# Reordering a norm, the weight splits and a final scaling in the opening of the second block

**Trace summary.** One profiled execution on the slowest core, in us unless ns is written; L12 is line 12 of the kernel. 1 busy time (PEld: TensorE's weight loads), 2 busy tenths in 40 slices (PEclk: granted clock), 3 DMA queues, 4 the chain that ended last, 5 costly groups with the idle time before them and its releaser, 6 DMA issues.

```text
span 760.5 us, 11499 instructions
## 1 busy us (share of the span) xinstructions
PE 734.5 (97%) x4542; PEld 518.0 (68%) x4542; DVE 410.8 (54%) x739; ACT 307.1 (40%) x547; POOL 29.0 (4%) x42
## 2 busy tenths in 40 slices
PE   7899999999998999999999999989999999999997
PEld 3597786444696344443454347868889999999885
DVE  1594704568856122211221148788768888888443
ACT  2463202556725002001110137735555666666333
POOL 0000021033000000000000000030000000000000
PEclk9999999999999999999999999999999999999999
DMA  9983023789789899999999999005405445495101
GB/s 373 395 334 118 15 97 111 273 319 397 284 335 390 313 427 427 427 419 427 429 429 420 421 429 404 29 0 176 186 1 212 152 190 220 134 418 220 59 0 56
DMA packets 19675, 199.00 MB, mean 262 GB/s; under 512 B 2192, under 2 KB 2704, under 8 KB 4016
## 3 DMA queue, kind: packets, MB, share of 16 engines
q1 hardware_dynamic: 18720, 194.82, 63.8%
q0 software_dynamic: 624, 3.28, 1.0%
q10 hardware_dynamic: 288, 0.30, 0.1%
HBM read 197.34 MB, written 1.05 MB: 261 GB/s over the span
## 4 chain that ended last, share of the span: by engine, by line
PE 80%; DMA 9%; DVE 6%; ACT 2%; issue 1%; SPq 0%; DVEq 0%; ACTq 0%
PE banks L1647 12%; PE banks L1961 8%; PE banks L1196 7%; PE banks L1684 6%; DMA ring<-in_w_up 5%; PE banks L1923 5%; PE banks L1921 5%; PE banks L1917 5%; PE banks L1407 2%; PE banks L1602 2%; DMA ring<-in_w_mod 2%; PE banks L1154 2%; PE banks L1444 2%; PE banks L1222 2%; PE banks L1226 2%; PE banks L1445 2%
## 5 line engine op out<-in xcount | busy, mean ns | idle before, releaser
L2010 DVE TENSOR_TENSOR w_lo<-ring,w_hi 128x1024 fp32r<-128x1024 f32 (+1 forms) x122 | 145.1, 1196 | 72.1 <-ACT w_hi L1070 25.3
L1647 PE MATMUL banks<-ring,att 128*64 128x512 f32 x448 | 113.1, 593 | 2.4 <-DMA ring<-in_w_up 2.4
L1647 PEld LDWEIGHTS banks<-ring,att 128*64 128x64 f32 x448 | 38.8, 137 | 58.3 <-issue 50.5
L769 ACT ACTIVATE w_hi<-ring 128x1024 fp32r<-128x1024 f32 x50 | 51.7, 1052 | 36.7 <-PE banks L1196 22.9
L2405 DVE TENSOR_TENSOR front<-front,banks 128x512 f32<-128x512 f32 x8 | 5.5, 688 | 94.9 <-PE banks L1647 94.9
L1065 ACT ACTIVATE w_hi<-ring 128x1024 fp32r<-128x1024 f32 x44 | 46.0, 1053 | 16.0 <-PE banks L1923 8.1
L1917 PE MATMUL banks<-h_hi,w_hi 128*128 128x256 f32 x320 | 44.9, 283 | 0.0
L1921 PE MATMUL banks<-h_hi,w_lo 128*128 128x256 f32 x320 | 44.9, 283 | 0.0
L1923 PE MATMUL banks<-h_lo,w_hi 128*128 128x256 f32 x320 | 44.9, 283 | 0.0
L1917 PEld LDWEIGHTS banks<-h_hi,w_hi 128*128 128x128 f32 x320 | 41.3, 192 | 0.0
L1923 PEld LDWEIGHTS banks<-h_lo,w_hi 128*128 128x128 f32 x320 | 41.3, 192 | 0.0
(11 more groups left out here) (383 smaller groups left out, 1488.2 us busy)
## 6 DMA issues: line engine op xcount, KB each, us to landing
ring<-in_w_up SPq DMA_DIRECT2D x21, 2048.0 KB, 9.2
ring<-in_w_mod SPq DMA_DIRECT2D x11, 2048.0 KB, 9.7
ring<-in_w_down SPq DMA_DIRECT2D x9, 2048.0 KB, 12.3
ring<-in_w_in SPq DMA_DIRECT2D x8, 2048.0 KB, 18.7
ring<-in_w_gate SPq DMA_DIRECT2D x8, 2048.0 KB, 14.5
ring<-in_w_up SPq DMA_DIRECT2D x12, 1024.0 KB, 7.9
ring<-in_w_down SPq DMA_DIRECT2D x9, 1024.0 KB, 13.8
big<-in_w_down SPq DMA_DIRECT2D x8, 1024.0 KB, 13.9
```

Of the source, the lines that this page charges most:

```text
L769: nc.scalar.activation(chunk_part(w_hi, chunk, c), chunk_src(chunk, c), ACT.Copy).then_inc(chunk_hi[stage], 1)
L1647: last = nc.tensor.matmul(bank[2 + j][CAP * e:CAP * (e + 1), :], xs[:, k, at:at + CAP], gate_or_up(n + e, k, odd), start=(k == (4 if turne ...
L2010: return V.tensor_tensor(dst, src, high.bitcast(F32), ALU.subtract)
```

**Old kernel.**

- median of 3 runs: 763.72 us (762.27 to 765.07)
- profiled execution: 762.27 us, span 760.5 us
- TensorE matmul busy: 734.5 us (97% of the span)
- VectorE busy: 410.8 us (54%)
- ScalarE busy: 307.1 us (40%)
- granted TensorE clock, 465 to 505 us: 1.00
- granted TensorE clock, 505 to 510 us: 0.66
- TensorE busy, 500 to 505 us: 1.58 of 5.00 us
- VectorE busy, 520 to 540 us: 18.43 of 20.00 us

**Reference program.**

```python
def rms_norm(x, g):
    xf = x.astype(jnp.float32)
    y = xf * lax.rsqrt(jnp.mean(xf * xf, axis=-1, keepdims=True) + EPS)
    return (y * g.astype(jnp.float32)).astype(x.dtype)

# end of first_block:  return rmsnorm(x, final_norm_g)
# second_block, 256 tokens of width 1024:
h = rms_norm(x, norm_mix_g[l])
z = h @ w_in[l]
u_a = gelu(z[..., 0:512]); v_a = gelu(z[..., 512:1024])
q_b, k_b, v_b = z[..., 1024:1536], z[..., 1536:2048], z[..., 2048:2560]   # 8 heads of 64
f_logit = z[..., 2560:] + f_bias[l]
out_a = spatial_gating(u_a, v_a, sg_ln_g[l], sg_w[l], sg_b[l])            # layer norm of v_a inside
out_b = forgetting_attention(q_b, k_b, v_b, f_logit)
x = x + concat([out_a, out_b]) @ w_out[l]
x = x + conv_ffn(rms_norm(x, norm_ffn_g[l]), w_up[l], w_conv[l], b_conv[l], w_down[l])
return rms_norm(x, norm_final_g)
```

**Change tried.** On ScalarE the square root of the norm factors now stands ahead of the high parts of chunks 4 to 7, and chunks 6 and 7 follow the evictions of v_a. On VectorE the low parts of chunks 4 to 7 now follow the norm's arithmetic, 5 to 7 also the copy of the spread factors for q and k. The eight multiplications of `xT` move from behind the spatial gating to between the low part of chunk 9 and the end of the layer norm, and read their factor from PSUM bank 7, not from a copy in SBUF; that copy is gone. TensorE therefore waits for them before it writes v 1 over bank 7. In the attention the low parts of chunks 19 to 23 move by one or two steps.

```diff
@@ ScalarE
             square(range(4, KD))
+            prefetch(ACT.Sqrt)
+            act.wait_ge(var, NORM_STEP[2] + 1)
+            nc.scalar.activation(rs[:, 0:4], rs[:, 0:4], ACT.Sqrt).then_inc(std, 1)
...
-            for c in range(4, 8):
+            for c in range(4, 6):
                 split2(c)
-            prefetch(ACT.Sqrt)
-            act.wait_ge(var, NORM_STEP[2] + 1)
-            nc.scalar.activation(rs[:, 0:4], rs[:, 0:4], ACT.Sqrt).then_inc(std, 1)
             prefetch(ACT.Gelu)
             act.wait_ge(inv2, 1)
             out_of_psum2(at2("va", 0))
             out_of_psum2(at2("va", 1))
+            for c in range(6, 8):
+                split2(c)
             out_of_psum2(at2("u", 0))
@@ TensorE
                 if s < 4:
+                    if s == 2:
+                        pe.wait_ge(y_made, KD)
                     product2("v", s // 2, (2 * (s % 2), 2 * (s % 2) + 1))
@@ VectorE
-            chunk_to_lo(1, CHUNK2, 4)
-            chunk_to_lo(1, CHUNK2, 5)
             s12 = bank[NORM_BANK[2]][:, 0:4].rearrange("p (q n) -> p n q", n=2)
             dve.wait_ge(sumsq, SUMMED[2] + 1)
             V.tensor_copy(rstd[:, 0:T], bank[NORM_BANK[2]][:, 0:T]).then_inc(sums_copied, 1)
-            chunk_to_lo(1, CHUNK2, 6)
             dve.wait_ge(sumsq, SUMMED[2] + 2)
...
             V.reciprocal(rs[:, 0:4], rs[:, 0:4]).then_inc(inv2, 1)
-            chunk_to_lo(1, CHUNK2, 7)
-            last_by_token, by_token = rstd[:, 0:T], rstd[:, T:2 * T]
-            dve.wait_ge(spread, 2)
+            chunk_to_lo(1, CHUNK2, 4)
+            by_token = rstd[:, T:2 * T]
+            dve.wait_ge(spread, 1)
             link(V.tensor_copy(by_token, bank[6][:, 0:T]))
-            link(V.tensor_copy(last_by_token, bank[7][:, 0:T]))
+            for c in range(5, 8):
+                chunk_to_lo(1, CHUNK2, c)
...
             layer_norm()
             for c in range(8, 10):
                 chunk_to_lo(1, CHUNK2, c)
+            dve.wait_ge(spread, 2)
+            dve.wait_ge(f_part, 1)
+            for k in range(KD):
+                V.scalar_tensor_tensor(xT[:, k, :], xT[:, k, :], v_("g_final", k), bank[7][:, 0:T],
+                                       ALU.mult, ALU.mult).then_inc(y_made, 1)
             layer_norm_end()
...
-            dve.wait_ge(f_part, 1)
-            for k in range(KD):
-                V.scalar_tensor_tensor(xT[:, k, :], xT[:, k, :], v_("g_final", k), last_by_token,
-                                       ALU.mult, ALU.mult).then_inc(y_made, 1)
...
-                split = {3: 16, 4: 17, 5: 18, 8: 19, 9: OUT2, 10: OUT2 + 1, 12: OUT2 + 2, 13: OUT2 + 3}
+                split = {3: 16, 4: 17, 5: 18, 6: 19, 7: OUT2, 8: OUT2 + 1, 11: OUT2 + 2, 12: OUT2 + 3}
```

**Outcome.** The kernel now needs 0.54% more time.

The changed kernel takes 767.07 us (median of 8 runs, 765.88 to 772.01), the kernel before 763.41 us (762.26 to 765.07, 8 runs): a ratio of 1.0054, 95% interval 1.0032 to 1.0077, so 3.7 us slower. The profiled execution took 766.77 us, with a span of 765.0 us against 760.5.

What follows compares the result with a forecast made beforehand. TensorE sets the pace, nearly always busy from 465 us to its gap before v 0's second half. 5.0 us won against 4.5 lost (waits 3.7, chunk 10 0.8), level to 0.5 us later: 764.3 us, range 761.5 to 767.5.

Steps and rivals of the forecast that it cites:

- the likeliest case: Whole kernel: 764.3 us, with TensorE level to 0.5 us later after v 0; chance 0.56 of a time within 0.3%.
- TensorE has to wait for chunks 4 and 5: Before the u product: TensorE waits 1.6, 1.0 and 1.1 us for chunk 4's high and low parts and chunk 5's low part.
- ScalarE's wait for the variance: ScalarE's first split starts only at about 468.4 us; chunk 4's high part comes at 469.5, wanted by TensorE at 467.9.
- The clock in those waits: At 468 to 474 us: if the clock also falls in the new waits, another 2 to 3 us are lost.
- the way to the other side: Strongest case against the forecast: clock falls at 468 to 474 us, time 767 us; slower by over 0.3% had 0.29.
- Chunk 10 late by another 0.8 us: Layer norm starts later on VectorE, the reciprocal moves by 4.5 us, and chunk 10's lateness loses 0.8 us more.
- The gap of 3.4 us and the low clock behind it go: Before the second half of v 0: TensorE's 3.42 us gap and 1.6 us of slow matmuls vanish, 5.0 us to be won.
- by as much: At the first softmax: GpSimd's work on the keys, shifted with the rest, holds it back by level to 0.5 us.
- The attention's splits "worth nothing certain": In the attention: the moved splits were taken as worth nothing certain, with no size given.

**Why the prediction was wrong.**

The main cause is the new order of the norm and the weight splits in front of the u product: TensorE waits 2.98 us for chunk 4 and 1.01 us for chunk 5, and its clock falls in between. With that order alone the stretch from the norm's sums to the first attention scores grew from 32.28 to 38.38 us, as in the changed kernel (38.04), and the kernel took 771.61 us against 763.75 (some 3 us of its profiled execution's time lie ahead of the stage, in code that was not changed). Moving the multiplications of xT wins 3.7 us against it, and the moved splits in the attention lose another 1.6. The prediction was 764.3 us, no change to speak of, with 0.56 on a time within 0.3%; the time was 767.07, 3.7 us slower. It lay within the range of 761.5 to 767.5 us, but the likeliest case was wrong. Two losses stood at nothing in its sum, the clock in the new waits and the splits in the attention, and the sum itself does not give the time that it names.

- **TensorE has to wait for chunks 4 and 5: right, and nearly sized.** Waits of 1.6, 1.0 and 1.1 us, 3.7 together, were forecast; the trace has 2.98 and 1.01 us, 3.99. The reason given for chunk 4, ScalarE's wait for the variance, is not the whole of it. With ScalarE's order of before put back in the changed kernel, the high parts were done by 468 us and TensorE still waited 2.09 and 1.42 us; the kernel took 765.9 us. The low parts stand behind the reciprocal and the spread on VectorE, which had idled 3.3 us just before: that alone costs 3.9 us of the stretch (36.17 against 32.28 us). What ScalarE's order costs alone was not measured.
- **The clock in those waits: the first missing term.** It was left out of the sum, without a reason, and kept as the way to the other side ("another 2 to 3 us are lost and the time is 767 us"). It happened. In the profiled execution it cost less than that, 1.4 to 1.8 us; the time came to 767 us because the attention lost 1.6 us as well. In the changed kernel the granted clock is 0.75 in 470 to 475 us, matmuls go from 0.39 to 0.63 us, and the spreading takes 1.91 us in place of 1.05. The stretch lost 5.76 us where the waits make 3.99. Of the other 1.8 us, 1.4 can be read off as the low clock's: 0.5 in the products between the waits and 0.86 in the spreading. The cost differs from execution to execution: with the same waits, a kernel that differs only in the attention had the clock at 0.58 and 0.50 in 470 to 480 us and lost 2.3 us more there. The Trainium skill, "TensorE: Matmul & The Clock Gate", under "What's actually happening", has 1.2 GHz for an idle engine and 2.4 GHz for a busy one; the trace agrees, the granted clock going between 1.00 and 0.50.
- **Chunk 10 late by another 0.8 us: wrong, it cost nothing.** The layer norm did come later, but the products did too, and TensorE waited 0.3 us there, as before. This term stood by luck in place of part of the clock's: the opening was forecast to lose 4.5 us and lost 5.76. The multiplications took 3.21 us where 3.5 were estimated, and of VectorE's old wait of 3.96 us for the root 0.54 us was left over, so they fitted in spite of the late start.
- **The gap of 3.4 us and the low clock behind it go: right.** With the multiplications moved alone the kernel took 759.07 us, and the stretch between the first two attention scores went from 11.19 to 7.52 us. About 5.0 us were to be won, 3.4 for the gap and 1.6 for the clock, with GpSimd's keys holding the first softmax back "by as much" as the products came late. 3.7 us came: 0.95 us of the difference is TensorE's wait for that softmax, and the low clock had cost 1.2 us, not 1.6 (3.68 and 0.95 less the gap of 3.42).
- **The attention's splits "worth nothing certain": the second missing term.** With the new table alone the kernel took 765.26 us, ratio 1.0024 (1.0009 to 1.0040). In steps 7 and 11 of the attention the low part of a later chunk (1.22 us) now runs on VectorE behind the eviction of a tile of k and ahead of the max and the row scaling of the next step; TensorE's transposes wait 1.17 and 1.16 us for it. VectorE was busy 18.43 of 20.00 us in that part of the trace before, and the prediction did not ask what work put there would push back.
- **The sum: its terms do not give its time.** 5.0 us to win and 4.5 to lose make 0.5 us faster, about 763.2 us. The prediction says level to 0.5 us later behind the v 0 product, and 764.3 us, which is 0.6 above the 763.7 us of then; only the softmax held back "by as much" stands between the two.

In all, 5.8 and 1.6 us were lost and 3.7 won. Each part put in alone changed its own stretch by 6.1, 1.75 and -3.67 us, 4.2 together, against 3.64 for the whole change. By the medians the parts are 7.9, 1.5 and -4.7 us, 4.7 together, against 3.7. So they add up to within about 1 us, and the order of norm and splits is the largest by either measure.

**What to carry to other kernels.**

A split of a weight chunk that needs only a DMA is filler: it belongs in front of a wait for a reduction, not behind it. Here VectorE's half of the split behind that wait was enough to lose 3.9 us, with ScalarE's half in its good place. Work is best moved into a wait that the trace shows, and here that also took it out from beside GpSimd, 3.25 us in place of 6.12. And where an engine is nearly always busy in a stretch (VectorE for 18.43 of 20 us here), each operation moved within it has to be checked against the next result that another engine waits for.

**What the runs showed of the hardware.**

- **VectorE beside GpSimd.** Eight multiplications of 128x256 with SBUF operands took 6.12 us while GpSimd worked on SBUF and 3.25 us while it was idle. The Trainium skill, "SBUF — State Buffer", in "SBUF: two separate sides", says of the port pair shared by the two that it is an exclusive lock, "not a bandwidth split", taken by a VectorE operation with two SBUF inputs against a GpSimd operation that reads SBUF; the trace agrees in direction. GpSimd pays too. Four of its operations took 3.65 us beside the multiplications and 2.80 us where VectorE ran none of them. The next four took 3.22 us with the multiplications beside them for part of the time, and 4.83 us with the low parts of chunks 14 and 15 beside them; these two low parts took 2.89 us in place of 2.34. The rows for 3.65 (before) and 2.80 (changed):

```profile
496.03 3.65 POOL L719 TENSOR_TENSOR arena<-arena,con 128x256 f32<-128x256 f32 x4 [32.11 <-ACT arena L1008]
```

```profile
502.65 2.80 POOL L719 TENSOR_TENSOR arena<-arena,con 128x256 f32<-128x256 f32 x4 [36.97 <-ACT arena L1011]
```

- **A gap's cost is not its length.** The wait of 2.98 us was the same in three profiles, the clock from 470 to 480 us was not: 0.75 and 0.91 in one, 0.86 and 0.80 in another, 0.58 and 0.50 in the third. The gap of 3.4 us ahead of the second half of v 0 stood in three profiles; from the first to the second scores it was 11.19 and 11.37 us in two of them and 12.25 us in the third, where the low clock lasted longer (0.50 in 505 to 510 us). The two kernels with only the multiplications moved, whose longest wait in this stage was 1.0 us, also spread least: 758.44 to 760.02 us over their 9 runs, against 765.88 to 772.01 for the changed kernel's 8. That the spread comes from these waits is likely and not shown: the clock also fell once at 195 us, far ahead of the stage, with the new order of norm and splits alone.
